# Four input tiles loaded from two DMA queues instead of one, in a hybrid decoder layer on eight cores

**Profile.** How to read it: one execution, slowest core, us unless ns; L and a number is a source line. 1 busy time by engine, 2 the same in 40 slices (tenths; PEclk the granted TensorE clock), 3 DMA queues, 4 the chain that set the end, 5 groups by cost and what they waited for, 6 DMA issues and landing times.

```text
span 163.2 us, 2237 instructions; the slowest of 8 cores (162.0 to 163.2 us)
## 1 busy us (share of the span) xinstructions
PE 147.8 (91%) x885; PEld 68.6 (42%) x885; DVE 74.3 (46%) x100; ACT 72.4 (44%) x96; POOL 17.6 (11%) x44
## 2 busy tenths in 40 slices
PE   6999999999999999999998989999999999766640
PEld 2289344344446444633554655555334333121110
DVE  0027999889042877869456764931202000000021
ACT  3396989855468465494929494050023000000010
POOL 6247000030300010100001204200000000000010
PEclk9999999999999999999999999999999999999996
DMA  3999999999999999999998999999999999999602
GB/s 124 253 303 321 345 342 349 347 301 333 306 297 279 399 328 309 318 349 337 346 331 321 317 289 311 317 327 353 313 359 325 357 353 341 323 355 302 228 0 64
DMA packets 8849, 49.70 MB, mean 305 GB/s; under 512 B 1042, under 2 KB 1699, under 8 KB 3848
## 3 DMA queue, kind: packets, MB, share of 16 engines
q1 hardware_dynamic: 8540, 49.02, 90.7%
q0 software_dynamic: 160, 0.40, 1.2%
q10 hardware_dynamic: 140, 0.15, 0.3%
HBM read 49.29 MB, written 0.27 MB: 304 GB/s over the span
## 4 chain that ended last, share of the span: by engine, by line
PE 49%; issue 36%; DMA 4%; ACT 3%; POOL 2%; DVE 2%; POOLq 0%; SPq 0%; DVEq 0%
PE bank L850 13%; PE bank L883 11%; DMA x_tok<-in_x_dram 4%; PE bank L937 4%; PE bank L866 4%; PE bank L816 2%; PE bank L891 2%; PE bank L860 2%; PE bank L823 2%; PE bank L1020 2%; POOL stat L435 2%; PE bank L827 1%; ACT split L482 1%; PE bank L892 1%; PE bank L921 1%
## 5 line engine op out<-in xcount | busy, mean ns | idle before, releaser
L642 DVE SCALAR_TENSOR_TENSOR split<-raw,stat,split 128x1024 f16<-128x1024 f32 (+1 forms) x12 | 21.6, 1816 | 5.2 <-ACT split L482 5.2
L1058 PE MATMUL bank<-split,hT 128*64 128x512 f32 x88 | 20.1, 597 | 3.9 <-DMA split<-in_w_down_dram 3.9
L850 PE MATMUL bank<-hT,split 128*128 128x512 f16 x96 | 22.0, 379 | 0.4 <-DVE split L633 0.4
L883 PE MATMUL bank<-split,hT 128*128 128x512 f16 x96 | 21.9, 379 | 0.0
L633 DVE SCALAR_TENSOR_TENSOR split<-raw,stat,split 128x1024 f16<-128x1024 f32 (+1 forms) x17 | 19.9, 1216 | 1.3 <-ACT split L472 1.3
L472 ACT ACTIVATE split<-raw,stat 128x1024 f16<-128x1024 f32 (+1 forms) x17 | 17.7, 1090 | 3.9 <-DMA raw<-in_w_in_dram 3.8
L482 ACT ACTIVATE split<-raw,stat 128x1024 f16<-128x1024 f32 (+1 forms) x14 | 19.1, 1385 | 0.0
L435 POOL TENSOR_TENSOR stat<-stat 128x1 f32<-128x1 f32 x6 | 6.3, 1056 | 108.9 <-DVE stat L666 108.9
L507 ACT ACTIVATE prob<-bank 128x512 f32<-128x512 f32 x1 | 0.6, 597 | 32.8 <-PE bank L1058 32.8
L797 DVE TENSOR_TENSOR mgg<-bank,rows 128x512 f32<-128x512 f32 x1 | 0.7, 692 | 30.8 <-ACT prob L507 30.8
L850 PEld LDWEIGHTS bank<-hT,split 128*128 128x128 f16 x96 | 9.2, 98 | 12.3 <-issue 1.8
(11 more groups left out here) (136 smaller groups left out, 165.4 us busy)
## 6 DMA issues: line engine op xcount, KB each, us to landing
raw<-in_w_up_dram SPq DMA_DIRECT2D x13, 1024.0 KB, 14.6
split<-in_w_down_dram SPq DMA_DIRECT2D x11, 1024.0 KB, 23.5
raw<-in_w_in_dram SPq DMA_DIRECT2D x8, 1024.0 KB, 13.1
split<-in_w_out_dram SPq DMA_DIRECT2D x4, 1024.0 KB, 19.0
raw<-in_w_down_dram SPq DMA_DIRECT2D x3, 1024.0 KB, 9.8
x_tok<-in_x_dram SPq DMA_DIRECT2D x4, 512.0 KB, 7.0
x_tok<-in_w_up_dram SPq DMA_DIRECT2D x2, 1024.0 KB, 12.1
split<-in_w_up_dram SPq DMA_DIRECT2D x1, 1024.0 KB, 13.8
```

What stands on the lines that cost most here:

```text
L642: nc.vector.scalar_tensor_tensor(out=to[:, 1, part], in0=raw_slot(u)[:, part], scalar=g_up_ws[:, c:c + 1], in1=to[:, 0, part], op0=ALU.mul ...
L850: ins = nc.tensor.matmul(score_bank(p)[:], in_chunk(S_K, w, c)[:, p * P:(p + 1) * P], hT[:, a, c, :], start=c == 0 and n == 0, stop=c == K ...
L883: ins = nc.tensor.matmul(v_bank(t)[:], hT[:, a, c, t * P:(t + 1) * P], in_chunk(S_V, w, c), start=c == 0 and n == 0, stop=c == KC - 1 and ...
L1058: ins = nc.tensor.matmul(ff_bank[h * TOK:(h + 1) * TOK, :], aT[:, c, :], direct(u)[0][:, place:place + HALF], start=c == 0, stop=u == UNIT ...
```

**Old kernel.**

| | before |
|---|---|
| median of 3 runs | 165.72 us (164.88 to 168.52) |
| profiled execution, its own time | 165.01 us |
| its span, slowest core | 163.2 us (all cores 162.0 to 163.2) |
| TensorE (PE) busy | 147.8 us, 91% |
| VectorE (DVE) / ScalarE (ACT) busy | 74.3 us / 72.4 us |
| moved by DMA | 49.70 MB, mean 305 GB/s |
| of it SyncE's queue (q1) | 49.02 MB, 90.7% of 16 engines' span |
| of it ScalarE's queue (q10) | 0.15 MB, 0.3% |

**Task.**

```python
def rmsnorm(x, g):
    y = x * lax.rsqrt(jnp.mean(x * x, axis=-1, keepdims=True) + EPS)
    return y * g

# x: (1, 512, 1024) float32, one layer
h = rmsnorm(x, g_mix_pre)
z = h @ w_in                                  # 1024 x 2048
u, q, k, v = jnp.split(z, [512, 1024, 1536], axis=-1)
y_pool = rmsnorm(pool_mixer(u, w_pool, pool_scale), g_pool_out)   # trailing means over 2, 4, 8, 16
y_attn = rmsnorm(moba_attention(q, k, v, rel_bias), g_attn_out)   # causal, 8 heads of 64
mix = jnp.concatenate([y_pool, y_attn], axis=-1) @ w_out          # 1024 x 1024
x = x + rmsnorm(mix, g_mix_post)
h = rmsnorm(x, g_mlp_pre)
ff = jnp.square(jax.nn.relu(h @ w_up)) @ w_down                   # 1024 x 4096, 4096 x 1024
x = x + rmsnorm(ff, g_mlp_post)
```

**Patch.** The second and fourth tile of x are issued by ScalarE, as the first two entries of its queue, ahead of the three loads of norm weights that were there. SyncE issues the first and third tile, and then goes on to w_in as before. Every semaphore, wait, buffer and all arithmetic stay.

```diff
         @block.sync
         def _(sp):
-            for t in range(NT):
+            for t in range(0, NT, 2):
                 sp.dma_start(x_tok[:, t, :], x[t * P:(t + 1) * P, :]).then_inc(x_in[t], 16)
...
         @block.scalar
         def _(act):
+            for t in range(1, NT, 2):
+                act.dma_start(x_tok[:, t, :], x[t * P:(t + 1) * P, :]).then_inc(x_in[t], 16)
             act.dma_start(gain_rows[0:16, :], gains[:, 0:2 * D].rearrange("o (r n) -> (o r) n", n=P)).then_inc(gain_in, 16)
```

**Estimate beforehand.** The prediction took the weight stream, not TensorE, to set the end, so a front 1.5 us late would cost nothing; crediting 0.4 us for faster loading gave 165.72 - 0.4 = 165.3 us, range 163.7 to 167.3.

**Outcome.** Run time went up by 1.6%.

The changed kernel took 168.2 us (median of 6 runs, 167.61 to 169.33), against 165.44 us (6 runs) for the kernel before: a ratio of 1.0162 with a 95% interval of 1.0097 to 1.0228. It is slower by about 1.6%. Medians are of all runs, ratios and their intervals of the runs in the faster of the chip's two states, so a ratio is not exactly the quotient of two medians. The profiled execution took 167.61 us, with a span of 165.9 us on its slowest core (core 1) and 163.7 to 165.9 over the cores; before, it was 162.0 to 163.2.

A forecast was written before the change was run, and what follows sets the result against it.

The forecast's parts named there:

- the first tile gets later, and the transposes with it: Front: first tile of x shares busy DMA engines with the second, lands 1.0 to 2.3 us later; squares and transposes shift similarly.
- the last tile of x lands as before: Front: the fourth tile of x should land about as before, because the same 2 MB precede it.
- the front's lateness: Start of the kernel, up to the first w_in matmul: later by some 1.5 us, not earlier.
- the end swallows a late front: End: TensorE's 5.5 us of waits for w_down swallow 1.5 us of late start; queued transfers make later refills cost nothing.
- 0.4 us of credit for a faster load of x: Load of x: two queues closing the whole speed gap would end 1.9 us earlier; 0.4 us of it credited.
- The slow rival: TensorE 2.3 us late, norm weights 1.2 more, refills pass all to the stream: 169.2 us; slower by over 2% 0.06.

**Why the prediction was wrong.**

The prediction was 165.3 us, 163.7 to 167.3, with no change beyond 2% as the likeliest outcome. The measured 168.2 us, a ratio of 1.0162 (1.0097 to 1.0228), lies above the range. That it is still within 2% is luck as far as the mechanism goes: the kernel was to gain 0.4 us, and lost 2.8.

**The main cause.** Loading the second and fourth tile of x through a second queue makes the start of the matmuls late: in the profiles by 2.7 us in the mean of the eight cores (19.2 against 16.5 us) and by 3.8 us on the slowest. The refills of the weight stream wait for buffers that this same work frees, so they come late by the same 3.8 us. The stream runs dry at 88 to 96 us, where the DMA engines of the slowest core are idle for 3.4 us instead of 0.6, and the end moves by 2.7 us. With all loads left where they were, and only the front made late by extra squares on ScalarE, the kernel took 170.0 us, where the kernel before took 165.8, with the same dry spell (DMA share 0.15 in 92 to 96 us). So the late front suffices, and reading through two queues as such isn't needed for the loss.

**Right in direction: the first tile gets later, and the transposes with it.** The prediction said 1.0 to 2.3 us later for the first tile. Over the cores it was squared at 6.0 to 8.5 us, against 4.1 to 5.9, which is 2.3 us later in the mean; from slowest core to slowest core it was 2.6 (8.15 us against 5.52), just beyond what was said. The trace shows the sharing itself: in 4 to 8 us, before and then after, the queues moved (packets, MB, share):

```profile
q1 hardware_dynamic: 271, 0.99, 96.2%
q10 hardware_dynamic: 24, 0.01, 2.4%
```

```profile
q1 hardware_dynamic: 155, 0.57, 63.6%
q10 hardware_dynamic: 139, 0.50, 41.7%
```

About the same bytes in the same time, now half of them on the queue of the tile that is needed second. When ScalarE issued its tiles 1.4 us later, the first tile landed by 4.4 to 6.0 us again. The Trainium skill ("DMA: Bandwidth & Descriptors", section "Issuing engines are not separate DMA queues") says that transfers run on the same 16 engines and interleave whichever engine started them, and that issuing from several saves only the time to issue. The rows above agree on the sharing.

**Wrong: the last tile of x lands as before.** The prediction held that the same 2 MB precede the fourth tile. On the slowest core it landed near 12.6 us (11.3 us after its issue at 1.3), where it was near 10.6 (8.4 us after its issue at 2.2). SyncE, with two tiles less to issue, issued its first unit of w_in at 1.71 us, where it was 2.94, and in 8 to 12 us the queues of the changed kernel moved:

```profile
q1 hardware_dynamic: 149, 0.83, 69.8%
q10 hardware_dynamic: 139, 0.41, 28.4%
```

By 12 us SyncE's queue had moved 0.22 + 0.57 + 0.83 = 1.62 MB, of which its two tiles of x are only 1.05. The rest, nearly all w_in, went ahead of the end of x.

**Too small: the front's lateness.** The prediction counted about 1.5 us. Besides the late end of x, the wait for the norm weights was missing, which moved behind 1 MB of x on ScalarE's queue. The prediction named this wait only in its slow case. Six of eight cores waited 0.4 to 1.8 us for them. With the norm weights moved to SyncE's queue the front came 0.9 us earlier in the mean, and the slowdown fell from 1.6% to 0.8% (the intervals, 1.0097 to 1.0228 and 1.0046 to 1.0123, overlap).

**Wrong, the step that failed: the end swallows a late front.** The prediction argued that TensorE's 5.5 us of waits for w_down leave room for 1.5 us, and that the stream, with several transfers queued, loses nothing by later refills. The waits at the end are no slack for the whole: they show that the stream sets the end, so what counts is whether the stream itself is held up. It was. The queue was not deep everywhere: already before, the share fell to 0.86 in 88 to 92 us, since SyncE had issued nothing from about 83 to 88.08 us, waiting for a buffer. There a late refill became idle engines: with the change the share fell to 0.63. Of the 3.8 us on the slowest core about 1.0 was absorbed (waits for w_down 5.5 to 4.5 us) and 2.7 passed. Removing the dry spell, by splitting one w_up unit earlier in the changed kernel with its front as late as ever, gave back about half of the mean span (164.7 to 163.7 us, against 162.6 for the unchanged kernel), while the same edit gave the unchanged kernel nothing measurable (ratio 1.0016, 0.9973 to 1.0059). The other half stays open. A second, smaller dip at 24 to 28 us (240 GB/s on the slowest core, where it was 343) was not tested by itself; in the mean of the cores it is only 0.2 us of idle time.

**Wrong: 0.4 us of credit for a faster load of x.** In the mean of the eight cores 1.58 MB had been moved by 8 us before and 1.56 with the change, and 5.43 MB by 20 us in both. Two queues brought nothing sooner.

**The slow rival had the mechanism.** The prediction's strongest way to slower was that a late first tile, the norm weights and late refills pass all of it to the stream, at 169.2 us. This is what happened, with somewhat less than all of it passed (2.7 us of 3.8 on the slowest core). It was given too little chance because the queue's depth was judged from the full share in 16 to 48 us instead of from the thinnest spot.

**What to carry to other kernels.**

Transfers that are needed in order are best issued in order on one queue. Where the DMA engines are already busy, a second queue split what they moved and added nothing here (5.43 MB by 20 us either way), and whatever lies behind the moved transfers (here three small loads that a matmul waits for) moves too. When a stream of loads sets the end, look at each place where its issuer waits for a buffer, and read the depth of the queue at the thinnest of them: a share below 1 in the steady part (0.86 here, beside a mean of 1.00) is the place to look for lateness that passes through. An engine's waits for that stream at the end are not slack for lateness that holds up the stream itself.

**What the runs showed of the hardware.**

- Two queues that were both busy took turns by packet, not by byte. With the second and fourth tile of x issued by ScalarE behind the norm weights, they moved 108 packets to 109 in 4 us, but 0.75 MB to 0.44, since SyncE's, for w_in, were larger (6.9 KB in the mean) than those of x (4.0 KB). So the queue with the small packets got the smaller part of the bytes, and a 512 KB tile that had been issued at 2.2 us landed only at 14.4.
- TensorE's granted clock fell to 0.50 on four of the eight cores of the changed kernel for some of the time from 7 to 13 us. Those are the cores whose first tile came latest (7.5 to 8.5 us), and TensorE sat idle before it (3.2 us on the slowest core). On the slowest core this cost little: its first 32 transposes took 3.87 us, the clock being back for most of them. With the front made late by extra squares it cost more: 5.44 us on the slowest core, where 32 transposes took 3.84 us at full clock.
